# RWKV low-rank columns of the input projection as 128 and 64, and the preparation's low-rank products in turn

## The chip, the cores and the metric

One core of a Trainium2 chip runs the whole layer as one program. The metric is the time of one execution on the device in microseconds; three executions of the kernel before are given, and one of it was profiled.

## What is computed

A layer for 2048 latent tokens and 256 context tokens of width 1024: normalisation and modulation, a projection to the inputs of two token mixers (HGRN2 and RWKV-7, both scanned in two directions), their output projection, and a mixture of experts. The change touches the RWKV inputs alone. Cut to that:

```python
p = h @ w_in                       # the last 1728 of 4288 columns are RWKV's
# r, k, v: 512 columns each; lwf, lwb, la: 32 each; lg: 96
p = p + (p_nb - p) * mu            # p_nb: mean of the four neighbours on the grid
w_logit = stack(w0[0] + tanh(lwf) @ w_decay2[0], w0[1] + tanh(lwb) @ w_decay2[1])
a = sigmoid(a0 + la @ w_a2)
g = sigmoid(lg) @ w_g2
```

So besides r, k and v there are 3 x 32 low-rank columns for two decays and `a`, and 96 for the gate.

## The kernel before

All engines run programs written by hand and meet by semaphores. Stages follow each other with a barrier. Two of them matter here.

**The RWKV projection** (`rw_projection`) takes 9 groups of 256 tokens, the first being the context. A group is normalised by VectorE (with 1/sigma from GpSimd, `norm`), transposed by TensorE (`turn`, L805), modulated out of PSUM by ScalarE and VectorE into `hT`, and multiplied by the weights, which stay in SBUF (`products`, L823): 14 products of 8 matmuls each, with 128 or 96 weight columns as the stationary operand and 256 tokens moving. Products 0 to 11 are r, k and v, 12 holds the three low-rank inputs (96 columns), 13 the gate's (96). Even products go to one PSUM bank that VectorE evicts, odd ones to another that ScalarE evicts (L769, L714). Of the context group the products 0 to 3 and 13 are not computed (`dead`). Once both have evicted the last product, GpSimd issues the group's two stores to DRAM (L674), then the store of `hT` (L665), and then makes 1/sigma for the next group, so `norm` on GpSimd stands behind the stores. TensorE's order is: turn of group g+1, products of group g. Between the context group and the two that follow, matmuls for the modulation (L277) stand in.

**The HGRN projection and the RWKV preparation** (`hg_projection_and_prep`) share a stage. A group of 256 tokens has 16 HGRN products on TensorE (L1000, 256 tokens moving; L997, 512 columns moving) and two chunks of 128 tokens of RWKV preparation. On each engine the two streams are merged once, when the program is written: every step carries a time between 0 and 1 (the numbers behind `yield`), and `side_by_side` puts the steps in that order. Groups 1 to 6 run in a loop of two groups, the rest is unrolled. For a chunk, VectorE mixes the 14 column tiles of 128 (`shift`, in `mix`), ScalarE makes `tanh` of the two decay inputs (L1146) and `sigmoid` of the gate's (L1147), and TensorE multiplies the low-rank inputs (L1218): three products `i` of 4 matmuls each, with 32 rows of weights, on rows 0 to 31, 32 to 63 and 64 to 95, into three PSUM banks. Then comes the gate's product (L1223), the norm (L1228), and the turned v (L1232). ScalarE makes sigmoids of the three banks (L1157), copies gates (L1162) and v (L1166); VectorE goes on with `a` (L1306) and ends at the operands (L1339), which TensorE transposes (L1242). The helper `emptied` waits until a bank has been read.

## Time and profile before

| | us |
|---|---|
| runs | 4488.19, 4491.84, 4509.91 |
| median of the runs | 4491.84 |
| span of the profiled execution | 4487.5 |
| RWKV projection, up to 578 us: TensorE busy | 475.9 of 578 |
| HGRN projection and RWKV preparation, 578 to 1400 us: TensorE busy | 753.6 of 822 |
| scans, readout, experts and the end, from 1400 us | 3087 |

For the profiled execution the profile gives the span from the first to the last instruction; it lies 4.3 us below the median of the runs. PE is TensorE, PEld its weight loads, DVE VectorE, ACT ScalarE, POOL GpSimd and SP SyncE. A matmul in float32 appears as two records, and the length of a record goes beyond the start of the next one, so the pace is read from starts.

### The profile page before, as it was taken

The page shows a single profiled execution, that of the slowest core. Times are in us where ns is not written, and L with a number is a line of the kernel's source. Part 1 is how long each engine was busy: PE and PEld are TensorE (multiplying, and loading weights), DVE is VectorE, ACT ScalarE, POOL GpSimd, SP SyncE. Part 2 cuts the span into 40 slices and gives each one's busy share as a digit, 9 for nine tenths or more (in the row PEclk, how much of TensorE's full clock was granted, in tenths as well). Part 3 has the DMA queues.
Part 4 walks back from the last instruction along what each step waited for, and adds up shares of the span by engine and source line. Part 5 has one row for each costly group of instructions (what it writes and reads, how often), then busy time and mean ns, then how long its engine had stood idle before and what let it go on. Part 6 is the DMA issues. An engine that isn't in the chain of part 4 may idle for free. (4 is left out here: it accounts for less than half of the span.)

```text
span 4487.5 us, 104862 instructions
## 1 busy us (share of the span) xinstructions
PE 4020.4 (90%) x40634; PEld 2714.7 (60%) x40634; DVE 2103.7 (47%) x3818; ACT 1154.2 (26%) x2839; POOL 1208.9 (27%) x1508
## 2 busy tenths in 40 slices
PE   5999969999997899999999958785999999999987
PEld 3777847666765789888888834444333333433333
DVE  2111156777674566666666648884111111111116
ACT  1000034443443344344344423320000000000000
POOL 0000011111010354454554534433222222222220
PEclk9999989999998999999999979886999999999999
DMA  9521156556555433432443354433566999999987
GB/s 285 217 69 60 51 163 200 192 196 196 188 182 167 129 126 97 137 128 93 139 130 92 101 175 143 134 108 134 217 262 256 378 403 395 401 398 420 420 359 309
DMA packets 328746, 925.40 MB, mean 206 GB/s; under 512 B 73480, under 2 KB 170952, under 8 KB 279616
## 3 DMA queue, kind: packets, MB, share of 16 engines
q1 hardware_dynamic: 274544, 772.02, 48.0%
q0 software_dynamic: 46928, 131.38, 8.2%
q10 hardware_dynamic: 6912, 16.78, 1.0%
q8 instruction: 275, 4.51, 0.4%
q14 instruction: 87, 0.71, 0.0%
HBM read 969.46 MB, written 208.53 MB: 263 GB/s over the span
## 5 line engine op out<-in xcount | busy, mean ns | idle before, releaser
L2676 PE MATMUL exp_gate_up<-exp_w_gate,exp_rows_and_rowsT 128*64 128x512 f32 x1664 | 730.1, 595 | 13.8 <-DMA exp_w_up<-in_moe_w_up_dram 12.7
L2676 PE MATMUL exp_gate_up<-exp_w_up,exp_rows_and_rowsT 128*64 128x512 f32 x1664 | 730.6, 595 | 0.0
L2676 PEld LDWEIGHTS exp_gate_up<-exp_w_gate,exp_rows_and_rowsT 128*64 128x64 f32 x1664 | 227.3, 138 | 480.8 <-issue 480.8
L823 PE MATMUL rwp_product<-rwp_hT,rwp_w_rw 128*128 128x256 f32 (+1 forms) x1936 | 422.6, 381 | 0.3 <-DVEq L766 0.3
L2627 DVE TENSOR_TENSOR exp_hidden<-exp_hidden,exp_gate_up 64x512 f32<-64x512 f32 x104 | 71.9, 692 | 700.1 <-ACT exp_hidden L2608 689.7
L823 PEld LDWEIGHTS rwp_product<-rwp_hT,rwp_w_rw 128*128 128x128 f32 (+1 forms) x1936 | 362.8, 188 | 58.4 <-issue 0.7
L1000 PE MATMUL hgp_product<-hgp_hT,const_w_hg 128*128 128x256 f32 x1664 | 380.8, 384 | 12.8 <-DVEq L981 12.8
L2701 PE MATMUL exp_down<-exp_w_down,exp_hiddenT 128*64 128x512 f32 x1664 | 380.0, 597 | 3.7 <-issue 0.7
L1000 PEld LDWEIGHTS hgp_product<-hgp_hT,const_w_hg 128*128 128x128 f32 x1664 | 314.7, 192 | 65.7 <-DVEq L981 15.4
L2608 ACT ACTIVATE exp_hidden<-exp_gate_up 64x512 f32<-64x512 f32 x104 | 61.3, 589 | 952.4 <-PE exp_gate_up L2676 952.4
L2585 POOL DMA_INDIRECT s_yb<-exp_out,exp_row_slot x104 | 105.0, 1009 | 568.6 <-PE exp_rows_turned L2661 443.0
L470 POOL TENSOR_TENSOR hg_scaled_qk<-hg_qkf,hg_exponent 128x256 f32<-128x256 f32 x224 | 202.9, 906 | 204.2 <-ACT hg_exponent L437 166.7
L997 PE MATMUL hgp_product<-const_w_hg,hgp_hT 128*128 128x512 f32 x544 | 242.0, 600 | 1.8 <-DVEq L981 1.8
L2209 PE MATMUL read_projected<-read_w_out,read_mixT 128*128 128x512 f32 x512 | 233.4, 615 | 3.7 <-DVE read_w_out L2074 2.3
L2701 PEld LDWEIGHTS exp_down<-exp_w_down,exp_hiddenT 128*64 128x64 f32 x1664 | 123.3, 136 | 185.8 <-issue 181.0
L2676 PEld LDWEIGHTS exp_gate_up<-exp_w_up,exp_rows_and_rowsT 128*64 128x64 f32 x1664 | 227.2, 138 | 0.0
L1592 PE MATMUL rw_inverse_bank<-rw_inverse_turned,rw_A_rho_beta 64*64 64x64 f32 x5760 | 200.0, 225 | 20.9 <-issue 16.5
L1600 PE MATMUL rw_inverse_bank<-rw_inverse,rw_X 64*64 64x64 f32 x5760 | 198.9, 222 | 22.2 <-issue 18.6
L2639 DVE TENSOR_TENSOR exp_out<-exp_down,exp_out_gate 128x512 f32<-128x512 f32 x104 | 71.9, 692 | 306.0 <-PE exp_down L2701 306.0
L1592 PEld LDWEIGHTS rw_inverse_bank<-rw_inverse_turned,rw_A_rho_beta 64*64 64x64 f32 x5760 | 184.8, 139 | 31.7 <-issue 27.0
L1600 PEld LDWEIGHTS rw_inverse_bank<-rw_inverse,rw_X 64*64 64x64 f32 x5760 | 183.1, 137 | 33.6 <-issue 28.8
L546 DVE TENSOR_TENSOR hg_exponent<-hg_logf_sum 128x512 f32<-128x512 f32 x224 | 195.3, 872 | 0.0
(418 smaller groups left out, 7143.2 us busy)
## 6 DMA issues: line engine op xcount, KB each, us to landing
exp_w_gate<-in_moe_w_gate_dram SPq DMA_DIRECT2D x208, 1024.0 KB
exp_w_up<-in_moe_w_up_dram SPq DMA_DIRECT2D x208, 1024.0 KB
exp_w_down<-in_moe_w_down_dram SPq DMA_DIRECT2D x104, 2048.0 KB
s_rw_in<-prep_operands SPq DMA_DIRECT2D x72, 514.0 KB, 4.1
rw_operands<-s_rw_in SPq DMA_DIRECT2D x72, 514.0 KB, 8.0
hg_qkf<-s_hg_in SPq DMA_DIRECT2D x36, 768.0 KB, 9.4
rw_tokens<-s_rw_tm SPq DMA_DIRECT2D x144, 192.0 KB, 4.9
const_w_hg<-in_w_mod_dram SPq DMA_DIRECT2D x24, 1024.0 KB, 17.8
```

The costliest lines, as they stand in the source:

```text
L470: nc.gpsimd.tensor_tensor(zk, level_views(k, d, l)[1], dk, ALU.mult)
L546: nc.vector.tensor_tensor(v, bv, ref.broadcast_to(bv.shape), ALU.subtract).then_inc(s["diff_ready"], 1)
L823: mm = nc.tensor.matmul(mp[o % 2][0:width, 0:GROUP], w_in[:, k, c0 - 5 * D_HG:c0 - 5 * D_HG + width], hT[b][:, k, :], start=(k == 0), stop ...
L997: mm = nc.tensor.matmul(self.mp[o % 4][:], self.hT[b][:, k, j * P:(j + 1) * P], self.w[:, k, c0:c0 + D_HG], start=(k == 0), stop=(k == KD ...
L1000: mm = nc.tensor.matmul(self.mp[o % 4][:, 0:GROUP], self.w[:, k, c0:c0 + P], self.hT[b][:, k, :], start=(k == 0), stop=(k == KD - 1))
L1592: i = nc.tensor.matmul(self.pa[d][q, v, j, :], self.ar[u][d][q, v, j, 0, :], self.rT[d][q, v, j, :], start=True, stop=True)
L1600: i = nc.tensor.matmul(self.pa[d][q, v, j, :], self.x[d][q, v, j, :], self.r[u][d][q, v, j, :], start=True, stop=True)
L2209: mm = self.nc.tensor.matmul(self.py[j][:], self.mT[:, k, :], self.w_out[:, k, j * 512:(j + 1) * 512], start=(k == 0), stop=(k == KD - 1))
L2585: pool.indirect_dma_start(out=S["yb"].rearrange("r (c e) -> (r c) e", c=2), out_offset=bass.IndirectOffsetOnAxis(ap=slot[u][:, 0:1], axis= ...
L2627: nc.vector.tensor_tensor(hid[u][H], hid[u][H], pgu[u][H], ALU.mult).then_inc(s["hid_ready"], 1)
L2676: i = nc.tensor.matmul(pgu[u][q:q + BLK], xT[:, k, r * BLK:(r + 1) * BLK], w[r][:, k, :], start=(k == 0), stop=(k == KD - 1))
L2701: i = nc.tensor.matmul(pd[u][c * 64 + x:c * 64 + x + BLK], hT[u][:, k, x:x + BLK], wd[r][:, k, c * 512:(c + 1) * 512], start=(k == 0), sto ...
```

## The change

The low-rank columns are cut anew: product 12 now has 128 columns (the three low-rank inputs and the first 32 of the gate), product 13 has the other 64. Product 13 is computed as two products of 128 tokens each, in turn, the first into PSUM partitions 0 to 63, the second into 64 to 127 (`HALF`); ScalarE copies them out with two instructions. In the preparation the gate's input now lies in two tiles, so its sigmoid is two instructions and `g2` holds its last 64 rows first. The three low-rank products of a chunk are issued in turn: column tile t of all three, then t+1, and the waits for the three banks stand ahead of them all. Stores, loads and constants follow the new cut. The core of the diff:

```diff
-        outs = [(5 * D_HG + j * P, P) for j in range(12)] + [(5 * D_HG + 12 * P, GATE_LORA), (5 * D_HG + 12 * P + GATE_LORA, GATE_LORA)]
+        outs = [(5 * D_HG + j * P, P) for j in range(13)] + [(5 * D_HG + 13 * P, GATE_REST)]
...
-                    for lo, hi, rows in ((4, 12, P), (12, 13, GATE_LORA)) if ctx_group else ((0, 12, P), (12, 14, GATE_LORA)):
+                    for lo, hi, rows in ((4, 12, P), (12, 13, P)) if ctx_group else ((0, 13, P), (13, 14, GATE_REST)):
...
-                        width = outs[o][1]
-                        nc.scalar.activation(ro[b][0:width, o, :], mp[1][0:width, 0:GROUP], ACT.Copy).then_inc(s["act_freed"], 1)
+                        if o == NO - 1:
+                            for u in range(2):
+                                i = nc.scalar.activation(ro[b][0:GATE_REST, o, u * P:(u + 1) * P], mp[1][HALF[u], 0:P], ACT.Copy)
+                        else:
+                            i = nc.scalar.activation(ro[b][:, o, :], mp[1][:, 0:GROUP], ACT.Copy)
+                        i.then_inc(s["act_freed"], 1)
...
+                        c = slice(c0 - 5 * D_HG, c0 - 5 * D_HG + width)
                         for k in range(KD):
-                            mm = nc.tensor.matmul(mp[o % 2][0:width, 0:GROUP], w_in[:, k, c0 - 5 * D_HG:c0 - 5 * D_HG + width], hT[b][:, k, :],
-                                                  start=(k == 0), stop=(k == KD - 1))
+                            if o < NO - 1:
+                                mm = nc.tensor.matmul(mp[o % 2][:, 0:GROUP], w_in[:, k, c], hT[b][:, k, :], start=(k == 0), stop=(k == KD - 1))
+                                continue
+                            for u in range(2):
+                                mm = nc.tensor.matmul(mp[o % 2][HALF[u], 0:P], w_in[:, k, c], hT[b][:, k, u * P:(u + 1) * P],
+                                                      start=(k == 0), stop=(k == KD - 1))
...
-        sp.dma_start(self.g2[:], A["rw_w_g2"][0]).then_inc(s["consts"], 16)
+        sp.dma_start(self.g2[0:GATE_REST], A["rw_w_g2"][0, GATE_HEAD:]).then_inc(s["consts"], 16)
+        sp.dma_start(self.g2[GATE_REST:], A["rw_w_g2"][0, 0:GATE_HEAD]).then_inc(s["consts"], 16)
...
-        nc.scalar.activation(self.sg[:], mix[0:GATE_LORA, 13, :], ACT.Sigmoid).then_inc(s["siglora_done"], 1)
+        nc.scalar.activation(self.sg[0:GATE_REST], mix[0:GATE_REST, 13, :], ACT.Sigmoid)
+        nc.scalar.activation(self.sg[GATE_REST:], mix[3 * LORA:, 12, :], ACT.Sigmoid).then_inc(s["siglora_done"], 1)
...
         for i in range(3):
             emptied(i)
-            src = self.th[i * LORA:(i + 1) * LORA, :] if i < 2 else mix[2 * LORA:3 * LORA, 12, :]
-            pe.sem_inc(self.K["turns"], 1)
-            for t in range(NPAIR):
+        pe.sem_inc(self.K["turns"], 1)
+        for t in range(NPAIR):
+            for i in range(3):
+                src = self.th[i * LORA:(i + 1) * LORA, :] if i < 2 else mix[2 * LORA:3 * LORA, 12, :]
                 mm = nc.tensor.matmul(ps[i][:, t * P:(t + 1) * P], self.w2[i * LORA:(i + 1) * LORA, t * P:(t + 1) * P], src, start=True, stop=True)
-            mm.then_inc(s["filled"], 1)
+                if t == NPAIR - 1:
+                    mm.then_inc(s["filled"], 1)
```

On TensorE, at the end of a group in the loop of the RWKV projection (`rwp_product` are the PSUM banks, `rwp_turned` the next group's transposes), before:

```order
L292 REGISTER_ALU
L823 MATMUL rwp_product<-rwp_hT,rwp_w_rw 128x256 x16
L292 REGISTER_ALU
L823 MATMUL rwp_product<-rwp_hT,rwp_w_rw 96x256 x16
L800 ISA
L802 REGISTER_ALU
```

and now:

```order
L294 REGISTER_ALU
L830 MATMUL rwp_product<-rwp_hT,rwp_w_rw 128x256 x16
L294 REGISTER_ALU
L830 MATMUL rwp_product<-rwp_hT,rwp_w_rw 128x256 x8
L833 MATMUL rwp_product<-rwp_hT,rwp_w_rw 64x128 x16
L805 ISA
L807 REGISTER_ALU
```

Of the last 16 matmuls on 96 columns and 256 tokens, 8 are on 128 columns and 16 on 64 columns and 128 tokens; the transposes follow as before.

On TensorE, at the first chunk of a group in the loop of the preparation (`prep_tanh_w` holds the inputs of the two decays, `prep_mixed` that of `a`; the REGISTER_ALU and ISA rows are waits and counts), before:

```order
L1000 MATMUL hgp_product<-hgp_hT,const_w_hg 128x256 x8
L1209 ISA
L292 ISA
L1218 MATMUL prep_bank<-prep_tanh_w,prep_low_rank_w 128x128 x4
L292 REGISTER_ALU
L1218 MATMUL prep_bank<-prep_tanh_w,prep_low_rank_w 128x128 x4
L292 ISA
L1218 MATMUL prep_bank<-prep_mixed,prep_low_rank_w 128x128 x4
L292 REGISTER_ALU
L1223 MATMUL prep_bank<-prep_gate_w,prep_sig_gate 128x512
```

and now:

```order
L294 REGISTER_ALU
L294 ISA
L1230 MATMUL prep_bank<-prep_tanh_w,prep_low_rank_w 128x128 x2
L1230 MATMUL prep_bank<-prep_mixed,prep_low_rank_w 128x128
L1230 MATMUL prep_bank<-prep_tanh_w,prep_low_rank_w 128x128 x2
L1230 MATMUL prep_bank<-prep_mixed,prep_low_rank_w 128x128
L1230 MATMUL prep_bank<-prep_tanh_w,prep_low_rank_w 128x128 x2
L1230 MATMUL prep_bank<-prep_mixed,prep_low_rank_w 128x128
L1230 MATMUL prep_bank<-prep_tanh_w,prep_low_rank_w 128x128 x2
L1230 MATMUL prep_bank<-prep_mixed,prep_low_rank_w 128x128
L294 REGISTER_ALU
L1236 MATMUL prep_bank<-prep_gate_w,prep_sig_gate 128x512
```

The 12 matmuls stay together at the same place, but three row groups alternate, and the waits for the banks have moved ahead of them.

On ScalarE, at the second chunk of a group (first group, unrolled; `hgp_sig` belongs to the HGRN stream), before:

```order
L1146 ACTIVATE prep_tanh_w<-prep_mixed 64x128
L1147 ACTIVATE prep_sig_gate<-prep_mixed 96x128
L932 ACTIVATE hgp_sig<-hgp_product 128x256
L933 ACTIVATE hgp_sig<-hgp_product 128x256
L1157 ACTIVATE prep_decay_sig<-prep_bank,prep_columns 128x128 x8
```

and now:

```order
L1156 ACTIVATE prep_tanh_w<-prep_mixed 64x128
L1157 ACTIVATE prep_sig_gate<-prep_mixed 64x128
L1158 ACTIVATE prep_sig_gate<-prep_mixed 32x128
L942 ACTIVATE hgp_sig<-hgp_product 128x256
L943 ACTIVATE hgp_sig<-hgp_product 128x256
L1168 ACTIVATE prep_decay_sig<-prep_bank,prep_columns 128x128 x8
```

One more instruction stands between `tanh` and the sigmoids of the low-rank products.

## Rows read from the trace of the kernel before

**Rows 1.** Timeline of all engines at a group's end: start, us, engine, line, [idle<-releaser].

```profile
343.91 0.38 ACT L714 ACTIVATE rwp_rw_out<-rwp_product 96x256 f32<-96x256 f32 x1 [6.52 <-PE rwp_product L823]
344.96 1.72 POOL L674 DMA_DIRECT2D s_rw_lat<-rwp_rw_out  x2 [53.78 <-ACT rwp_rw_out L714]
...
348.04 1.69 DVE L746 TENSOR_SCALAR rwp_x<-rwp_x,rwp_mean_var,rwp_rstd 128x1024 f32<-128x1024 f32 x2 [4.04 <-POOL rwp_rstd L660]
...
349.09 3.65 PE L805 MATMUL rwp_turned<-const_ident,rwp_x 128*128 128x128 f32 x16 [5.22 <-DVE rwp_x L746]
```

**Rows 2.** Groups of instructions, shapes apart, on TensorE: xcount | busy us, mean ns | idle.

```profile
L823 PE MATMUL rwp_product<-rwp_hT,rwp_w_rw 128*128 128x256 f32 x1664 | 364.1, 381 | 0.3 <-DVEq L766 0.3
```

**Rows 3.** Windows: length, busy PE, PEld, DVE, ACT, POOL (xcount), PEclk, DMA share, GB/s.

```profile
578.00:1400.00 822.00, 753.57 (x3216) 533.87 (x3216) 559.13 (x802) 358.83 (x787) 91.84 (x178) 0.95 0.57 187
```

**Rows 4.** Timeline of TensorE in three groups of the preparation.

```profile
769.37 1.37 PE L1218 MATMUL prep_bank<-prep_tanh_w,prep_low_rank_w 32*128 32x128 f32 x13
...
771.56 1.13 PE L1223 MATMUL prep_bank<-prep_gate_w,prep_sig_gate 96*128 96x512 f32 x2
...
788.56 0.63 PE L1242 MATMUL prep_bank<-const_ident,prep_decay 128*128 128x128 f32 x4 [0.77 <-DVEq L1339]
...
810.39 1.34 PE L1218 MATMUL prep_bank<-prep_tanh_w,prep_low_rank_w 32*128 32x128 f32 x13 [1.26 <-ACT prep_tanh_w L1146]
...
825.86 0.63 PE L1242 MATMUL prep_bank<-const_ident,prep_decay 128*128 128x128 f32 x4 [0.57 <-DVEq L1339]
...
901.37 1.34 PE L1218 MATMUL prep_bank<-prep_tanh_w,prep_low_rank_w 32*128 32x128 f32 x13 [1.26 <-ACT prep_tanh_w L1146]
...
917.76 0.60 PE L1242 MATMUL prep_bank<-const_ident,prep_decay 128*128 128x128 f32 x4
...
1341.83 1.34 PE L1218 MATMUL prep_bank<-prep_tanh_w,prep_low_rank_w 32*128 32x128 f32 x13 [1.40 <-ACT prep_tanh_w L1146]
...
1359.90 0.60 PE L1242 MATMUL prep_bank<-const_ident,prep_decay 128*128 128x128 f32 x4
```

**Rows 5.** Window behind the low-rank products at 1341.83, columns as in rows 3.

```profile
1343.00:1350.00 7.00, 7.00 (x23) 3.84 (x22) 4.59 (x8) 4.97 (x15) 2.14 (x4) 0.56 0.51 186
```

**Rows 6.** Timeline of TensorE in the scans and in the expert stage.

```profile
1701.26 1.09 PE L519 MATMUL hg_out_psum<-hg_v,hg_scores 64*64 64x128 f32 x16
1702.28 1.09 PE L522 MATMUL hg_out_psum<-hg_v,hg_scores_across 128*64 128x128 f32 x8
...
3602.14 0.59 PE L2676 MATMUL exp_gate_up<-exp_w_gate,exp_rows_and_rowsT 128*64 128x512 f32 x1
3602.14 0.59 PE L2676 MATMUL exp_gate_up<-exp_w_up,exp_rows_and_rowsT 128*64 128x512 f32 x1
3602.57 0.59 PE L2676 MATMUL exp_gate_up<-exp_w_gate,exp_rows_and_rowsT 128*64 128x512 f32 x1
```

**Rows 7.** Timeline of ScalarE, then of VectorE, in one group of the preparation.

```profile
777.55 0.60 ACT L1166 ACTIVATE prep_v_tokens<-prep_bank 128x512 f32<-128x512 f32 x1 [3.30 <-PE prep_bank L1232]
...
809.84 0.31 ACT L1146 ACTIVATE prep_tanh_w<-prep_mixed 64x128 f32<-64x128 f32 x1 [7.30 <-DVEq L1283]
810.06 0.29 ACT L1147 ACTIVATE prep_sig_gate<-prep_mixed 96x128 f32<-96x128 f32 x1
...
811.55 2.18 ACT L1157 ACTIVATE prep_decay_sig<-prep_bank,prep_columns 128x128 f32<-128x128 f32 x8 [0.66 <-PE prep_bank L1218]
...
778.55 0.42 DVE L954 TENSOR_TENSOR hgp_q_out<-hgp_product,hgp_sig 128x256 f32<-128x256 f32 x1 [3.12 <-ACT hgp_sig L930]
...
814.88 0.69 DVE L1306 SCALAR_TENSOR_TENSOR prep_decay<-prep_a,prep_columns 128x512 f32<-128x512 f32 x1 [1.51 <-ACT prep_a L1157]
```

**Rows 8.** Timeline where the second low-rank product meets the third.

```profile
811.68 0.27 PE L1218 MATMUL prep_bank<-prep_mixed,prep_low_rank_w 32*128 32x128 f32 x1
...
811.68 0.27 PE L1218 MATMUL prep_bank<-prep_tanh_w,prep_low_rank_w 32*128 32x128 f32 x1
...
811.79 0.27 PE L1218 MATMUL prep_bank<-prep_mixed,prep_low_rank_w 32*128 32x128 f32 x1
```

More of the change, by code:

```diff
@@ L45 @@
 GATE_LORA = 96
+GATE_HEAD = P - 3 * LORA
+GATE_REST = GATE_LORA - GATE_HEAD
 D_IN = 5 * D_HG + 3 * D_RW + 3 * LORA + GATE_LORA
@@ L767, in outputs @@
                             continue
-                        width = outs[o][1]
-                        nc.vector.tensor_copy(ro[b][0:width, o, :], mp[0][0:width, 0:GROUP]).then_inc(s["dve_freed"], 1)
+                        nc.vector.tensor_copy(ro[b][:, o, :], mp[0][:, 0:GROUP]).then_inc(s["dve_freed"], 1)
                 def ahead(g, b, half, row):
@@ L1054, in consts @@
         A, s = self.A, self.s
-        sp.dma_start(self.mu[:, 0:12], A["rw_mu"][0, 0:12 * P].rearrange("(t p) -> p t", p=P)).then_inc(s["consts"], 16)
-        sp.dma_start(self.mu[0:GATE_LORA, 12:14], A["rw_mu"][0, 12 * P:].rearrange("(t p) -> p t", p=GATE_LORA)).then_inc(s["consts"], 16)
+        sp.dma_start(self.mu[:, 0:13], A["rw_mu"][0, 0:13 * P].rearrange("(t p) -> p t", p=P)).then_inc(s["consts"], 16)
+        sp.dma_start(self.mu[0:GATE_REST, 13:14], A["rw_mu"][0, 13 * P:].rearrange("(t p) -> p t", p=GATE_REST)).then_inc(s["consts"], 16)
         for j, src in enumerate((A["rw_w0"][0, 0], A["rw_w0"][0, 1], A["rw_a0"][0], A["rw_k_k"][0], A["rw_k_a"][0],
@@ L1062, in consts @@
         sp.dma_start(self.w2[2 * LORA:, :], A["rw_w_a2"][0]).then_inc(s["consts"], 16)
-        sp.dma_start(self.g2[:], A["rw_w_g2"][0]).then_inc(s["consts"], 16)
-    N_CONSTS = 16 * 12
+        sp.dma_start(self.g2[0:GATE_REST], A["rw_w_g2"][0, GATE_HEAD:]).then_inc(s["consts"], 16)
+        sp.dma_start(self.g2[GATE_REST:], A["rw_w_g2"][0, 0:GATE_HEAD]).then_inc(s["consts"], 16)
+    N_CONSTS = 16 * 13
     def step_of(self, q, d, c):
@@ L1077, in load @@
         ctx = isinstance(q, int) and q < 2
-        for lo, hi, rows in ((4, 12, P), (12, 13, GATE_LORA)) if ctx else ((0, 12, P), (12, 14, GATE_LORA)):
+        for lo, hi, rows in ((4, 12, P), (12, 13, P)) if ctx else ((0, 13, P), (13, 14, GATE_REST)):
             if ctx:
@@ L1123, in pool_start @@
         o.link(nc.gpsimd.memset(self.raw[:, 13, :], 0.0))
-        o.link(nc.gpsimd.memset(self.raw[GATE_LORA:, 12, :], 0.0))
-        o.link(nc.gpsimd.memset(self.mu[GATE_LORA:, 12:14], 0.0))
+        o.link(nc.gpsimd.memset(self.mu[GATE_REST:, 13:14], 0.0))
         o.link(nc.gpsimd.memset(self.pair[:], 0.0))
```

## The prediction

> **What bounds the kernel now.** I read the two stages that the change touches, each in the timeline, from the engine that is busiest back to what it waits for; nothing after them is edited, so a microsecond won at a stage's end should move all that follows.
>
> In the RWKV projection TensorE is the bound. ScalarE evicts every second product, and at 343.91 it waited 6.52 us for TensorE after an eviction of 0.38 [rows 1]: 6.90 us for two products of 8 matmuls over 256 tokens, 3.45 us each, here both of 96 columns. Those of 128 columns cost the same: 364.1 us for 1664 records, and a matmul in float32 shows as two, so 3.50 us for 16 records [rows 2], slow stretches included. Between groups stands one chain behind the last product: ScalarE evicts it, GpSimd, which waited 53.78 us for that eviction, issues the stores and then makes the next group's 1/sigma, VectorE waits 4.04 us for that, and TensorE sits idle 5.22 us until the normalised rows come [rows 1]. A shorter last product moves this whole chain forward.
>
> In the stage of the HGRN projection with the RWKV preparation TensorE is busy 753.6 of 822 us [rows 3], but who ends a wait changes along a group. A group has two chunks, and so two places with low-rank products. At the **first place** (769.37) TensorE comes without a wait, spends 2.19 us to the gate product at 771.56, and 19.19 us after its start waits 0.77 us for VectorE [rows 4]. At the **second** it waited 1.26 us for tanh, and what follows decides: at 810.39 the next wait on VectorE's operands (825.86) ends 15.47 us after the start and TensorE sat idle 0.57 us there, so VectorE's chain is the longer one; at 901.37 the same stretch is 16.39 us and at 1341.83 18.07 us, with no wait shown: there TensorE is the longer one [rows 4]. The difference is the clock: granted 0.56 on average (so mostly 1.2 instead of 2.4 GHz) from 1343 to 1350 us, right behind a wait of 1.40 us and the low-rank products [rows 4, 5].
>
> **Part 1: the columns as 128 and 64.** Product 12 grows from 96 to 128 columns at no price: the two forms cost the same [rows 1, 2]. Product 13 becomes 16 matmuls of 64 columns by 128 tokens, alternately in the two halves of the array's columns. Do the halves run together? In the expert stage a gate and an up record, each on 64 columns and 512 tokens, both start at 3602.14 and the next pair at 3602.57 [rows 6]: 0.43 us a pair, so 0.107 us for 128 tokens, and 16 pairs are 1.72 us. Nearest in size is the line of 16 records of 64x64 on 128 tokens, 1.02 us (1701.26 to 1702.28) [rows 6]; 32 such would be 2.04 us. 16 records by pairs should be 0.86 us, so 0.16 us is left over, which I take as paid once when the form of the tiles changes: 1.72 + 0.16 = 1.88 us. I take this value, since both rows then fit. Saved: 3.45 - 1.88 = 1.57 us, with ends 1.41 and 1.73.
>
> The Trainium skill, TensorEngine Tiling (Array Packing), Key Properties, speaks against this part: changing the tiling mode drains the engine. The 0.16 us above agrees with it in kind; without that rule the product would be 1.72 us and the saving some 1.3 us larger over eight groups.
>
> The eviction of product 13 becomes two instructions on ScalarE. Two small ones start 0.22 us apart (809.84, 810.06) [rows 7], so the last lands about 0.15 us later than one of 0.38 us [rows 1]. That is on the chain at the five boundaries with a turn right behind and at the stage's end: 6 x 0.15 = 0.9 us. VectorE's statistics don't become the next bound: it stood ready 4.04 us before GpSimd answered [rows 1]. The context group has no product 13. Stores and loads of the latent groups carry the same bytes in the same number of DMAs. On SyncE one constant load more and one with a third of the elements stand at the start of the preparation, ahead of the first rows it loads: set against each other at nothing, once.
> Part 1: 8 x 1.57 - 0.9 = **11.7 us** (ends 10.4 and 13.0).
>
> **Part 2: three low-rank products in turn.** 12 matmuls, 24 records, on 32 rows of the array each. Today the order is by product, and still the trace shows overlap where one product meets the next: a record of the second and one of the third both start at 811.68, and the third's next at 811.79 [rows 8]: 0.11 us a record in each of two row groups at the same time. With all three in turn 8 x 0.11 = 0.88 us plus about 0.2 us until the gate product starts is 1.08 us instead of 2.19: 1.1 us less. If only two ever run together it is 12 x 0.11 + 0.2 = 1.5 us: 0.7 less. I take 1.1: the row groups that overlap do so at their full pace. The waits for the three banks now all stand ahead of the first matmul; the last reader of any of them is VectorE's bonus copy, which stands ahead of the shift's end in VectorE's order, so it is done before tanh and the wait costs nothing.
>
> How much of this passes on? At the first place: TensorE goes on through a group product and the norm and turned v to ScalarE, which waited 3.30 us for exactly that (777.55); VectorE waits 3.12 us behind ScalarE (778.55) and is then close to gapless until the next tanh [rows 7]. So the 0.77 us wait and the second place come as much earlier: all 1.1 us, 8 times, **8.8 us**. In the first group the wait is on operands and nothing passes.
>
> At the second place the chain is another: ScalarE starts its sigmoids at 811.55, when the first low-rank product is whole, and runs twelve, and VectorE waits 1.51 us for the third set (814.88) [rows 7]. In turns the first product is whole after 8 steps as today, so this chain, and the 15.47 us, stay. Only what TensorE has beyond 15.47 can be won: nothing at the stretch of 15.47 (once), 0.9 us at those like 16.39 (four), the full 1.1 at those like 18.07 (three): **6.9 us**. What was a wait of 0.57 us grows to 1.7 where VectorE is late. ScalarE's sigmoid of the gate becomes two, 0.2 us more, hidden by its 0.66 us wait before 811.55 [rows 7]; without that cover it would be 0.2 us at 9 places, 1.8 us.
> Part 2: **15.7 us** (ends 5.6, with 0.7 at the first places alone, and 20.3, below).
>
> **Sum.** 11.7 + 15.7 = 27.4 us. The profiled execution's span is 4487.5 us and becomes 4460; the median of the runs lies 4.3 us above that span, so the forecast is 4491.8 - 27.4 = **4464 us**, 0.6% less.
>
> **Rivals.**
> (a) The clock stays up behind the second place, since a shorter stretch of low-rank work follows the wait. For: the first places, with no wait ahead, lead into no such stretch. Against: the wait of 1.26 us remains. Then each stretch falls to 15.47: 3 x 2.6 + 4 x 0.92 = 11.5 instead of 6.9, and the time is 4459.
> (b) The second place gives nothing, because ScalarE's chain starts a little later than today (row groups shared unevenly) and the 16.39 us stretches turn out bound by VectorE too: only 8.8 + 11.7 = 20.5 us, 4471.
> (c) The wait that grows at the operands (0.57 to 1.7 us) brings the lower clock there. Price: the 2.6 us between 18.07 and 15.47, eight times, 20.8 us. 4485.
> (d) The weight loads don't overlap. The low-rank records would each take 0.11 us one after the other: 24 x 0.11 + 0.2 = 2.84 us, 0.65 more than now at 16 places, 10.4 us lost against 11.7 won: 4490. Against it: two streams at 0.11 [rows 8]. The Trainium skill, TensorE: Matmul & The Clock Gate, LDWEIGHTS, has the rule that would lead here: a load of 32 rows takes as long as one of 128, since columns set it. The two streams agree with that length but not with loads that queue.
> (e) Slower: tiles run one at a time. Then a record of 128 tokens costs what those on one half alone cost, 8 records in 1.09 us at 1702.28, 0.136 us [rows 6]: product 13 is 32 x 0.136 = 4.36 us (0.91 over today, 8 times, 7.3) and the low-rank products 24 x 0.136 + 0.2 = 3.47 us (1.28 over, 16 times, 20.5), with 0.9 for the evictions 28.7 us: 4520. For product 13 it decides once a pair of records costs more than 3.45 / 16 = 0.216 us. Against it: pairs that start together [rows 6, 8].
>
> **How the numbers follow.** Forecast 0.46, (a) 0.16, (b) 0.16, (c) 0.10, (d) 0.06, (e) 0.06. The time is the forecast's, 4464. The best ends of both parts give 13.0 + 20.3 = 33.3 us, 4459; the worst without a rival 10.4 + 5.6 = 16 us, 4476. A median of three runs moves by several us by itself (the three lie 21.7 us apart), and with (c) inside 0.12 is left out: range 4452 to 4486. About 0.5%, 22 us, is what a measurement of this kernel can tell from no change; the forecast lies only 5 us beyond. Below 4469: four fifths of the forecast, nearly all of (a), a third of (b): 0.58. Above 4514: most of (e): 0.04. Between: 0.38.
>
> **What would show it.** Product 13 at 1.9 us between its first record and its eviction's start, with two halves starting together; the turn's idle time still near 5.2 us. Low-rank records starting three at a time, 1.1 us to the gate product at either place. At the first place 18.1 us from start to operands and a wait still near 0.8; at the second a wait of up to 1.7 us, and no stretch of 18.07 unless the clock is lower longer. The forecast fails if those waits take up more than the second place's share, if low-rank records start one by one, or if the granted clock falls behind the longer wait.

## The result

The changed kernel takes 4452.75 us (median of 4 runs, 4445.66 to 4458.4), the kernel before beside it 4490.01. The ratio is 0.9905, with a 95% interval of 0.9883 to 0.9926; on the 4491.84 us that the prediction started from this is 4449 us. So it is faster, as forecast (4464), but by 0.95% and not by 0.6%, and 3 us below the lower end of the range. The span of the profiled execution went from 4487.5 to 4451.8 us, 35.7 us less where the sum had 27.4.

Where the 35.7 us lie is read from starts in each trace: the first low-rank product, the low-rank products of every chunk, and the fifth group of matmuls into `rw_inverse_bank` at the head of the scans (1416.09 us before, 1379.72 after), here called the fifth inverse product, behind which nothing is edited. The back edge of a loop is the jump from its end to its start.

| stretch | sum | measured |
|---|---|---|
| RWKV projection, up to the first low-rank product (600.31, now 589.74) | 11.7 | 10.6 |
| nine stretches from a first place to the second place of its group | 8.8 | 7.5 |
| nine stretches from a second place on, at the back edges of the loop | 0 | 6.3 |
| the same, the rest of them | 6.9 | 12.0 |
| behind the fifth inverse product | 0 | -0.7 |

The projection did what was said. In the timeline of the kernel after at a group's end (start, us, engine, line, idle time before it and what released it; answers [rows 1]):

```profile
336.20 1.97 PE L833 MATMUL rwp_product<-rwp_hT,rwp_w_rw 128*64 128x128 f32 x32
338.22 0.55 ACT L717 ACTIVATE rwp_rw_out<-rwp_product 64x128 f32<-64x128 f32 x2 [4.98 <-PE rwp_product L833]
...
339.44 1.79 POOL L676 DMA_DIRECT2D s_rw_lat<-rwp_rw_out  x2 [51.88 <-ACT rwp_rw_out L717]
341.23 0.58 POOL L667 DMA_DIRECT2D s_hT<-rwp_hT  x1
341.83 1.45 POOL L662 TENSOR_TENSOR rwp_rstd<-rwp_mean_var,const_minus_half 128x1 f32<-128x1 f32 x2
342.43 1.69 DVE L752 TENSOR_SCALAR rwp_x<-rwp_x,rwp_mean_var,rwp_rstd 128x1024 f32<-128x1024 f32 x2 [2.58 <-POOL rwp_rstd L662]
343.49 3.65 PE L810 MATMUL rwp_turned<-const_ident,rwp_x 128*128 128x128 f32 x16 [5.32 <-DVE rwp_x L752]
```

ScalarE waits 4.98 us for the last product instead of 6.52, and the chain behind it is the same one: TensorE sits idle 5.32 us where it was 5.22.

In the preparation, TensorE's timeline of the kernel after, at one first place and three second places (answers [rows 4]):

```profile
754.44 0.38 PE L1230 MATMUL prep_bank<-prep_tanh_w,prep_low_rank_w 32*128 32x128 f32 x2
754.46 0.37 PE L1230 MATMUL prep_bank<-prep_mixed,prep_low_rank_w 32*128 32x128 f32 x1
...
755.54 1.12 PE L1236 MATMUL prep_bank<-prep_gate_w,prep_sig_gate 96*128 96x512 f32 x2
...
772.46 0.63 PE L1255 MATMUL prep_bank<-const_ident,prep_decay 128*128 128x128 f32 x4 [0.68 <-DVEq L1352]
...
794.46 0.38 PE L1230 MATMUL prep_bank<-prep_tanh_w,prep_low_rank_w 32*128 32x128 f32 x2 [1.35 <-ACT prep_tanh_w L1156]
...
810.04 0.60 PE L1255 MATMUL prep_bank<-const_ident,prep_decay 128*128 128x128 f32 x4
...
880.66 0.38 PE L1230 MATMUL prep_bank<-prep_tanh_w,prep_low_rank_w 32*128 32x128 f32 x2 [1.35 <-ACT prep_tanh_w L1156]
...
896.16 0.63 PE L1255 MATMUL prep_bank<-const_ident,prep_decay 128*128 128x128 f32 x4 [1.07 <-DVEq L1352]
...
1308.33 0.38 PE L1230 MATMUL prep_bank<-prep_tanh_w,prep_low_rank_w 32*128 32x128 f32 x2 [1.40 <-ACT prep_tanh_w L1156]
...
1323.35 0.63 PE L1255 MATMUL prep_bank<-const_ident,prep_decay 128*128 128x128 f32 x4 [0.53 <-DVEq L1352]
```

Three products start together, the gate product stands 1.10 us behind the first (2.19 before), and the first place reaches its operands after 18.02 us with a wait of 0.68. At the second places the stretch is 15.50 us at 880.66, 15.58 at 794.46 and 15.02 at 1308.33; at the same three places before it was 16.39, 15.47 and 18.07 [rows 4]. None behind a wait is above 15.63 us. The clock goes with it: here are the windows behind two of those places, which begin 1.1 us behind the first low-rank record (length, busy time of each engine, mean granted clock of TensorE, DMA share, GB/s; answers [rows 5]).

```profile
1309.40:1316.40 7.00, 6.76 (x21) 3.00 (x19) 4.87 (x8) 6.71 (x17) 2.13 (x4) 1.00 0.52 186
...
795.60:802.60 7.00, 6.92 (x17) 3.27 (x16) 4.74 (x8) 6.31 (x17) 2.16 (x4) 0.76 1.06 352
```

From here on a window is the seven microseconds that begin 2 us behind the first low-rank record of a second place. The first group stands apart, because its second place has no wait. The windows of the eight places with a wait had before mean clocks of 0.54, 1.00, 0.76, 0.76, 0.76, 0.76, 0.52 and 0.51; after, 1.00 six times and 0.76 twice.

The other gain stands at the back edge of the loop over pairs of groups. TensorE's timeline before had there

```profile
855.00 5.40 PE L1000 MATMUL hgp_product<-hgp_hT,const_w_hg 128*128 128x256 f32 x16 [2.22 <-DVEq L981]
```

and the kernel after has

```profile
836.78 3.62 PE L1010 MATMUL hgp_product<-hgp_hT,const_w_hg 128*128 128x256 f32 x16
```

The wait of 2.22 us is gone, and so is the slow pace of the 16 records behind it. At 1034.23 there was a second such wait of 1.84 us. In the table of DMA queues (packets, MB, share) the line with the transfers of instruction code differs, before:

```profile
q8 instruction: 275, 4.51, 0.4%
```

and after:

```profile
q8 instruction: 257, 4.21, 0.4%
```

### The profile page after: what moved, and what is told of

It is laid out like the page before. It is cut to its first block and busy times, and to the rows that moved or that the text cites. A ratio compares the mean times of both kernels' runs of the same rounds, so it can differ in the third digit from the quotient of the medians.

```text
span 4451.8 us, 105113 instructions
## 1 busy us (share of the span) xinstructions
PE 3978.8 (89%) x40762; PEld 2681.3 (60%) x40762; DVE 2104.5 (47%) x3818; ACT 1159.2 (26%) x2865; POOL 1203.9 (27%) x1507
## 5 line engine op out<-in xcount | busy, mean ns | idle before, releaser
L830 PE MATMUL rwp_product<-rwp_hT,rwp_w_rw 128*128 128x256 f32 x1808 | 395.2, 381 | 0.3 <-DVEq L772 0.3
L830 PEld LDWEIGHTS rwp_product<-rwp_hT,rwp_w_rw 128*128 128x128 f32 x1808 | 346.0, 192 | 48.0 <-issue 0.9
L1613 PE MATMUL rw_inverse_bank<-rw_inverse,rw_X 64*64 64x64 f32 x5760 | 199.2, 223 | 17.1 <-issue 13.9
```

The source lines that it names most:

```text
L830: mm = nc.tensor.matmul(mp[o % 2][:, 0:GROUP], w_in[:, k, c], hT[b][:, k, :], start=(k == 0), stop=(k == KD - 1))
L1613: i = nc.tensor.matmul(self.pa[d][q, v, j, :], self.x[d][q, v, j, :], self.r[u][d][q, v, j, :], start=True, stop=True)
```

## The experiments

Each kernel was compared with the kernel before on the same chip. Since the stages behind the preparation vary by themselves (from the fifth inverse product to the end it was 3057 to 3076 us in the thirteen traces), a stage is judged by its own starts first, and "preparation" is the time from the first low-rank product to the fifth inverse product: 815.8 us before, 790.0 after.

### The changed kernel again

> The changed kernel once more, to see which of its surprises repeat. Two gains were larger in its first trace than the prediction's terms: the operands behind every second place of a pair of groups stand 15.0 to 15.6 us behind the low-rank products, where the sum had taken them to stay at 15.5 to 18.1 less 0.9 on average, and the two waits of TensorE of 2.22 and 1.84 us at the back edge of the loop over pairs (each followed by slow products) were gone. Theory A (both belong to the kernel): the granted clock stays at 1.0 in at least six of the nine 7-us windows behind the second places, no wait over 1.5 us at the back edges, span 4451 +- 6, ratio 0.990. Theory B (one lucky execution): two or more windows near 0.5 again, or a wait over 1.5 us at a back edge, span above 4458.

4452.14 us, ratio 0.9915 (0.9897 to 0.9933). First low-rank product at 589.71, preparation 790.1 us, seven of nine windows at 1.00 and two at 0.76 and 0.77, no wait of TensorE over 0.6 us at the back edges. Theory A: both surprises belong to the kernel.

### One part at a time

```diff
         for i in range(3):
             emptied(i)
-            src = self.th[i * LORA:(i + 1) * LORA, :] if i < 2 else mix[2 * LORA:3 * LORA, 12, :]
-            pe.sem_inc(self.K["turns"], 1)
-            for t in range(NPAIR):
+        pe.sem_inc(self.K["turns"], 1)
+        for t in range(NPAIR):
+            for i in range(3):
+                src = self.th[i * LORA:(i + 1) * LORA, :] if i < 2 else mix[2 * LORA:3 * LORA, 12, :]
...
```

applied to the kernel before (the in-turn order alone), and the reverse of it applied to the changed kernel (the re-cut alone).

> The kernel before with the low-rank products in turn and nothing else: the columns stay cut as 128 x 12, 96 and 96. Theory A (the second places gain because TensorE is busy in 32 rows for 1.1 us and not for 2.2): RWKV projection as before, the preparation stage shorter by 25 us as in the changed kernel, with the clock up behind the second places; span 4462, ratio 0.9943. Rival (the rest of the second places' gain comes with the re-cut, whose shorter projection shifts the stage or whose added weight and activation steps change what meets what): the stage is shorter by the 16 us of the prediction, the windows behind the second places stay at 0.5 to 0.8; span 4472, ratio 0.9965.

> The changed kernel with its low-rank products product by product, as before: the re-cut alone. Theory A: RWKV projection shorter by 11.3 us as in the changed kernel, the preparation stage as in the kernel before but for 0.7 us of one more weight load ahead of it; gate products 2.19 us behind the first low-rank product, operands at the second places 15.5 to 18.1 us behind it with granted clocks of 0.5 to 0.8; span 4477, ratio 0.9975. Rival (the re-cut brings the clock or the back edges their gain): operands at the second places 15.5 to 16.0, no wait over 1.5 us at the back edges; span 4465, ratio 0.995.

In turn alone: ratio 0.9958 (0.9944 to 0.9972). The preparation fell to 793.1 us, 22.7 less, with one window of the eight at 0.76 and none lower. The forecast of 25 us assumed the back edges too, but their waits stayed. TensorE's timeline of that kernel:

```profile
852.07 3.50 PE L1000 MATMUL hgp_product<-hgp_hT,const_w_hg 128*128 128x256 f32 x15 [1.65 <-issue]
```

Its releaser is "issue": TensorE waited for nothing that the profile shows. The first low-rank product stood at 602.64, 2.3 us later than before, and 5.0 us more lie behind the fifth inverse product, where nothing was edited, so the whole gained less than its stage.

The re-cut alone: ratio 0.9952 (0.9934 to 0.9970), more than the 11 us it was given. First low-rank product at 590.76, and the preparation is 809.6 us, 6.2 shorter: the waits at the back edges are gone (257 transfers), as the rival said, but the clocks are not mended, as theory A said. Five of eight windows are at 0.76 or lower, three of them at 0.52 to 0.57. One of these windows, and TensorE's timeline at a back edge:

```profile
715.80:722.80 7.00, 7.00 (x14) 3.41 (x14) 4.46 (x8) 4.73 (x13) 2.17 (x4) 0.53 1.07 378
...
848.00 3.62 PE L1010 MATMUL hgp_product<-hgp_hT,const_w_hg 128*128 128x256 f32 x16
```

So each part brings one of the two surprises.

### What keeps the clock up

Three more orders, all on the changed kernel: the twelve products one product after the other behind the three waits; the twelve in turn, issued twice; and two in turn, the third behind them.

```diff
-        for t in range(NPAIR):
-            for i in range(3):
-                src = self.th[i * LORA:(i + 1) * LORA, :] if i < 2 else mix[2 * LORA:3 * LORA, 12, :]
+        for i in range(3):
+            src = self.th[i * LORA:(i + 1) * LORA, :] if i < 2 else mix[2 * LORA:3 * LORA, 12, :]
+            for t in range(NPAIR):
...
```
```diff
-        for t in range(NPAIR):
-            for i in range(3):
...
+        for again in range(2):
+            for t in range(NPAIR):
+                for i in range(3):
...
```
```diff
-        for t in range(NPAIR):
-            for i in range(3):
...
+        for i, t in [(i, t) for t in range(NPAIR) for i in range(2)] + [(2, t) for t in range(NPAIR)]:
...
```

> The changed kernel with its three waits ahead and one instruction on the turns, as it has them, but the twelve low-rank products in the order of before (four of the first product, four of the second, four of the third). Theory A (what counts is three row groups at work together): as the re-cut alone, gate at 2.19 us, second places throttled, span 4477. Rival (fewer instructions between the products, or the waits in front, bring the gain): gate below 2.0 us, or second places at 15.5 with the clock up although the gate stays at 2.19; span below 4465.

> The changed kernel with the twelve low-rank products in turn issued twice over (the second time into the same places, with the same values): three row groups at work together as in the changed kernel, but for 2.2 us as in the order of before; the gate product should stand 2.18 us behind the first of them. It takes 18 x 1.08 = 19 us more by itself. In three executions of the in-turn kernels all 24 second places in the loop and behind it kept the clock, in three of the product-by-product kernels 7 of 24 did. Theory A1 (what brings the clock down is how long TensorE runs in 32 rows behind its wait of 1.3 us): the clock falls again, operands at the second places at 15.5 to 19, mixed, with at least three of eight throttled; span 4452 + 19 + 8 = 4479. Theory A2 (what brings it down is that one row group works at a time, however long): all second places keep the clock, operands there at 15.5 to 16.6, none above 17.0; span 4471.

> The changed kernel with only the first two low-rank products in turn and the third behind them: gate product at some 1.6 us, between 1.10 and 2.19. First places lose 0.5 us each against the changed kernel. Theory A1 and A2 both put it between the two kernels: the second places throttled more rarely than in the order of before (17 of 24) and more often than with three in turn (none of 24); if none of eight is, the step from two row groups to three is not needed for the clock and the span is 4462; if three or more are, 4470.

The old order with the waits ahead, ratio 0.9942 (0.9924 to 0.9959), TensorE's timeline at a second place:

```profile
801.28 1.59 PE L1230 MATMUL prep_bank<-prep_tanh_w,prep_low_rank_w 32*128 32x128 f32 x13 [1.35 <-ACT prep_tanh_w L1156]
...
804.46 2.08 PE L1235 MATMUL prep_bank<-prep_gate_w,prep_sig_gate 96*128 96x512 f32 x2
...
819.29 0.60 PE L1254 MATMUL prep_bank<-const_ident,prep_decay 128*128 128x128 f32 x4
```

and its window:

```profile
803.30:810.30 7.00, 7.00 (x19) 3.88 (x18) 3.83 (x6) 4.08 (x13) 2.16 (x4) 0.59 1.07 381
```

Here the clock had fallen within the low-rank products already (3.18 us to the gate product instead of 2.19), and the stretch is 18.01 us. Two of its eight windows were at 0.53 and 0.59, two at 0.76, four at 1.00. The waits and the number of instructions are thus not the cause. The span of 4461.1 would have fitted the rival, though its conditions are not met: 6 us of its gain lie behind the fifth inverse product.

In turn, twice, ratio 0.9955 (0.9938 to 0.9973), the same view:

```profile
803.12 0.38 PE L1231 MATMUL prep_bank<-prep_tanh_w,prep_low_rank_w 32*128 32x128 f32 x2 [1.38 <-ACT prep_tanh_w L1156]
...
805.11 1.13 PE L1237 MATMUL prep_bank<-prep_gate_w,prep_sig_gate 96*128 96x512 f32 x2
...
819.48 0.63 PE L1256 MATMUL prep_bank<-const_ident,prep_decay 128*128 128x128 f32 x4 [1.04 <-DVEq L1353]
```

and its window:

```profile
805.10:812.10 7.00, 6.78 (x21) 3.00 (x19) 3.87 (x6) 6.62 (x17) 2.16 (x4) 1.00 1.07 381
```

TensorE works in 32-row products for 1.99 us behind a wait of 1.38, nearly as long as the 2.16 of the old order, and all eight windows stand at 1.00; the eight stretches are 16.36 (six) and 15.92, 0.9 us above those of the changed kernel, just what the second round costs. The span is 4470.5, forecast 4471 under A2. So it is not the length of the low-rank work that decides whether the clock falls, as rival (a) of the prediction had it, but whether its row groups work one at a time or together. Why the one lets the clock fall is not shown. Over the three kernels with the old order (before, the re-cut alone, this one) 16 of 24 windows were below 1.00, half of them at 0.51 to 0.59. (The expectation counted 17; one stretch was missed.) In the changed kernel's two traces and the in-turn order alone it was 5 of 24, all at 0.76 or 0.77; the expectations, which went by the length of the stretch, counted none of 24. Over all eight traces of kernels that issue three row groups in turn and once, those of the sections below included, it was 10 of 64, none lower than 0.76.

Two in turn, ratio 0.9910 (0.9885 to 0.9935), the same view:

```profile
968.30 0.82 PE L1229 MATMUL prep_bank<-prep_tanh_w,prep_low_rank_w 32*128 32x128 f32 x10 [1.35 <-ACT prep_tanh_w L1156]
...
969.95 1.99 PE L1235 MATMUL prep_bank<-prep_gate_w,prep_sig_gate 96*128 96x512 f32 x2
...
984.22 0.60 PE L1254 MATMUL prep_bank<-const_ident,prep_decay 128*128 128x128 f32 x4
```

It stands between: gate at 1.65 us, five of eight windows at 0.76 to 0.78, none lower, those stretches 15.92 us. The preparation is 795.9 us, 5.9 above the changed kernel. The 4470 that the expectation gave to three or more low windows is wrong: a window at 0.76 costs only 0.45 us here, because TensorE has a wait of 1.04 for VectorE's operands to spend first.

### The back edges

To the in-turn order alone, and to the changed kernel:

```diff
             def _(pe):
+                for _ in range(128):
+                    pe.sem_inc(K["turns"], 1)
                 group_rounds(pe, lambda g, b: side_by_side(h.pe(pe, g, b), itertools.chain(*halves(p.pe, pe, g))))
```

> The kernel before with the low-rank products in turn (no re-cut), and 128 semaphore instructions on TensorE ahead of the preparation stage, where TensorE waits 33 us anyway. The kernels with the columns cut as before (the kernel before, and the in-turn order alone) show 275 and 274 transfers of instruction code of 16 KB and TensorE's waits of 1.65 to 2.22 us at two back edges of the loop over pairs; the three with the re-cut show 257 and no such wait. The re-cut gives TensorE about that many more instructions ahead of the loop. Theory C (what counts is where the loop lies in the stream of instructions): 257 transfers, no wait of TensorE over 1 us at a back edge, the preparation stage from its first low-rank product to the third inverse product 790 us instead of 793, span 4469. Rival (the re-cut's own work takes the waits away): 274 transfers, two waits of 1.6 to 2.1 us, 793 us.

> The changed kernel with 128 semaphore instructions on TensorE ahead of the preparation stage, where TensorE waits 34 us anyway: the converse of the shifted in-turn kernel, in which the same instructions took TensorE's two waits at the back edges away (1.65 and 2.03 us) and brought the transfers of instruction code from 274 to 257. Theory C (what counts is where the loop lies in the stream of instructions, in steps of the 16 KB that one such transfer has): a further shift can bring the waits back; then 270 or more transfers, a wait of TensorE of 1.5 us or more at one or two back edges, span 4456 to 4460. Rival (the 128 instructions help by themselves, or any shift does): 257 transfers, no such wait, 4452.

In turn, shifted: ratio 0.9934 (0.9914 to 0.9955) against 0.9958 without the shift; the intervals overlap, so the stage itself has to decide. 257 transfers and no wait of TensorE at the back edge; its timeline there:

```profile
849.05 3.62 PE L1000 MATMUL hgp_product<-hgp_hT,const_w_hg 128*128 128x256 f32 x16
```

The preparation is 788.3 us instead of 793.1 (the expectation says the third inverse product; its 793 is the time to the fifth). The changed kernel, shifted: ratio 0.9940 (0.9921 to 0.9959), 275 transfers, and TensorE's timeline has the wait again:

```profile
838.28 3.50 PE L1010 MATMUL hgp_product<-hgp_hT,const_w_hg 128*128 128x256 f32 x15 [1.86 <-issue]
```

and one of 1.68 us at 1011.96; the preparation is 793.0 us, 3 longer, the span 4457.7. When the code arrives fits too. In the kernel before, the queue of instruction code has one packet between 850 and 853 us (packets, MB, share). It starts at 852.3, and TensorE's wait of 2.22 us runs from 852.8 to 855.0:

```profile
q8 instruction: 1, 0.02, 2.4%
```

In each of the four kernels with the waits (before, the in-turn order alone, the changed kernel shifted, and the one with product 13 whole, below) such a packet starts 5.9 to 8.0 us ahead of the first place's low-rank products at both back edges; in the others but one there is none in the 24 us ahead of them. The same 128 instructions, executed in an idle stretch, take the waits away from one kernel and bring them to the other: what counts is where the loop lies in TensorE's stream of instructions. The re-cut moved it, since product 13 is 16 matmuls and not 8, and so the place was lucky. (The exception is the kernel with the low-rank products twice: it has 276 transfers, with packets near both back edges, and no such wait. A transfer alone is not enough.)

### Product 13 without its halves

```diff
-                            for u in range(2):
-                                mm = nc.tensor.matmul(mp[o % 2][HALF[u], 0:P], w_in[:, k, c], hT[b][:, k, u * P:(u + 1) * P],
-                                                      start=(k == 0), stop=(k == KD - 1))
+                            mm = nc.tensor.matmul(mp[o % 2][0:width, 0:GROUP], w_in[:, k, c], hT[b][:, k, :], start=(k == 0), stop=(k == KD - 1))
```

> The changed kernel with its product of 64 columns as 8 matmuls over all 256 tokens and one eviction, instead of 16 of 128 tokens in two column halves: this part of the change alone undone. If a matmul's time goes by its tokens and the halves do run together, the product takes 3.45 us again instead of 1.90, the eviction chain behind it is 0.2 us shorter, so the first low-rank product comes 8 x 1.55 - 6 x 0.2 = 11 us later, at 601, the preparation stage behind it is as in the changed kernel (790 us to the fifth inverse product), span 4463, ratio 0.9935. Rival (64 columns are cheaper by themselves): the product takes under 3 us, first low-rank product before 598, span under 4460.

Ratio 0.9958 (0.9945 to 0.9971). Groups of instructions by form, over 150 to 600 us: a record of 64 columns costs what one of 128 does, as [rows 2] let expect.

```profile
L825 PE MATMUL rwp_product<-rwp_hT,rwp_w_rw 128*128 128x256 f32 x1507 | 331.2, 383 | 0.0
L825 PE MATMUL rwp_product<-rwp_hT,rwp_w_rw 128*64 128x256 f32 x128 | 29.3, 382 | 0.0
```

The last product takes its full time again, and the five group periods from the fourth turn on sum to 293.3 us, in the changed kernel 283.7: 1.9 us a group, 1.4 of it expected (1.55 less the 0.2 of the evictions). The first low-rank product comes at 606.6, 16.9 us later instead of 11; 4.4 us of that are there before the fourth turn, of which one product explains 1.4 (that start moves between 173.7 and 179.1 us in the thirteen traces). The waits at the back edges are back too, with 274 transfers: without the added matmuls the loop lies where it did. TensorE's timeline at the first of them (the second is 1.80 us):

```profile
858.31 3.50 PE L1001 MATMUL hgp_product<-hgp_hT,const_w_hg 128*128 128x256 f32 x15 [1.88 <-issue]
```

### Two versions that go on from here

The rows at a group's end show a chain that nobody needs: GpSimd issues stores before it makes the deviation for which VectorE and then TensorE wait. One kernel puts the deviation first; the other goes on from it and puts VectorE's statistics and scaling of a group between evictions two groups earlier.

```diff
+                turned(0, 0)
+                turned(1, 1)
                 stores(0, 0)
...
+                        turned(2 * i + 2 + b, b)
                         stores(2 * i + 1 + b, 1 - b)
```
```diff
                         nc.vector.tensor_copy(ro[b][:, o, :], mp[0][:, 0:GROUP]).then_inc(s["dve_freed"], 1)
+                        if then is not None and o == 2:
+                            o_.g, o_.k = then, 0
+                            norm(then, b)
+                        if then is not None and o == 6:
+                            scale(then, b)
...
```

VectorE's loop is reordered to match. Here `turned` holds the wait for `hT`, its store and `norm(g + 1)`; `stores` what is left.

> The changed kernel with GpSimd's share of the RWKV projection in another order: the store of a group's turned tokens and the inverse deviation of the next group stand ahead of the store of the products of the group before, instead of behind it. In the changed kernel VectorE waits 2.58 us for the deviation, because GpSimd issues two stores of 1.79 us and one of 0.58 first, and TensorE's idle time between two groups is 5.3 us. Expected: that idle time 2.4 to 2.9 us shorter at the six or seven places between groups, the projection 15 us shorter, ratio to the kernel before 0.987; rival: the wait moves on to the stores or to ScalarE's evictions (2.2 us of them stand behind the last product) and the idle time falls by under 1 us a place, ratio 0.990.

> The kernel with GpSimd's deviation ahead of the stores, and VectorE's part of it moved too: from the fifth group on, the statistics of a group's rows and their scaling stand between the evictions of the products of two groups before (statistics behind the second of VectorE's seven, scaling behind the fourth), instead of behind the last. In the kernel it is made from TensorE is idle 3.1 to 3.2 us ahead of the turn of each group and runs the turn and what follows for 7 us at a mean granted clock of 0.6 to 0.76. Expected: no idle time over 0.5 us at the last five turns, the clock up there, a group period of 49 to 50 us instead of 53.6, the projection some 25 us shorter than in that kernel and 40 us shorter than in the changed kernel; span 4410, ratio 0.982. Rival: TensorE then waits for VectorE's evictions, since its two banks are 3.45 us apart and the statistics take 3.4 us, so half of it comes back: period 51 to 52, span 4422, ratio 0.9845.

The first: 4433.53 us, ratio 0.9866 (0.9842 to 0.9891). Timeline of all engines at a group's end:

```profile
331.35 1.97 PE L839 MATMUL rwp_product<-rwp_hT,rwp_w_rw 128*64 128x128 f32 x32
...
334.79 1.44 POOL L662 TENSOR_TENSOR rwp_rstd<-rwp_mean_var,const_minus_half 128x1 f32<-128x1 f32 x2 [46.19 <-DVE rwp_mean_var L753]
...
335.38 2.27 DVE L758 TENSOR_SCALAR rwp_x<-rwp_x,rwp_mean_var,rwp_rstd 128x1024 f32<-128x1024 f32 x2 [0.38 <-POOL rwp_rstd L662]
335.94 1.82 POOL L678 DMA_DIRECT2D s_rw_lat<-rwp_rw_out  x2
336.44 1.06 PE L816 MATMUL rwp_turned<-const_ident,rwp_x 128*128 128x128 f32 x8 [3.12 <-DVE rwp_x L758]
```

TensorE is idle 3.12 us instead of 5.32, VectorE waits 0.38 instead of 2.58, and the first low-rank product comes 17.1 us earlier, at 572.68.

The second: 4407.37 us, ratio 0.9824 (0.9810 to 0.9837). TensorE's timeline there, with no idle time before the turn:

```profile
271.12 1.97 PE L854 MATMUL rwp_product<-rwp_hT,rwp_w_rw 128*64 128x128 f32 x32
...
273.02 1.97 PE L831 MATMUL rwp_turned<-const_ident,rwp_x 128*128 128x128 f32 x16
```

and the window behind it:

```profile
273.00:280.00 7.00, 7.00 (x42) 6.37 (x41) 3.07 (x9) 3.44 (x10) 2.37 (x3) 1.00 0.54 164
```

The turn takes 1.97 us instead of 3.65, the group period is 48.69 us, and the first low-rank product comes at 548.66, 41 us earlier than in the changed kernel; 40 were expected. The rival, evictions that come late, did not appear. The span is 4396.1 us, 14 below the forecast, since the stages behind the fifth inverse product are 15 us shorter than in the changed kernel; nothing was changed there, and no cause was looked for. The profiled execution is also the fastest of five, and their median, 4407.37 us, lies close to the 4410 expected.

## Why the prediction was right and where it was wrong

**Part 1, right.** The step from 3.45 to 1.88 us is confirmed by starts: 271.12 to 273.02, 1.90 us, in the last kernel, where the turn follows without a wait. The pace of pairs in [rows 6] carried over to 128 tokens: the pairs start 0.109 us apart in the trace, and 0.18 us stand over the 1.72 forecast for the pairs. The Trainium skill, TensorEngine Tiling (Array Packing), Key Properties, says that a change of the tiling mode drains the engine; the 0.18 us agree with it in kind. The sum left a part out: in the kernel after, the first record of product 13 starts 0.31 us behind the last of product 12, whose own records stand 0.216 us apart, so 0.09 us more go ahead of it, 0.7 us over eight groups. TensorE's last work of the stage ended 11.2 us earlier (11.7 forecast, 10.4 to 13.0; the upper end adds up to 12.9). One pair of traces does not settle that to a microsecond: the first low-rank product stands at 600.3, 602.6 and 603.0 us in the three traces with the old columns, and at 588.7 to 592.3 in the seven that have the new ones and an otherwise unedited projection. The wait ahead of it grew from 33.28 to 33.95 us. That this is the constants' extra load, set at nothing, is not shown: the in-turn order alone, which has the old loads, waits 33.85.

**Part 2, first places, right.** 1.10 us instead of 2.19, forecast 1.08, all three row groups at work; the wait of 0.77 became 0.68, and the second place came 0.7 to 1.1 us earlier in seven of eight cases. In one it didn't: at 1018.72 TensorE waits 0.76 us for VectorE, which had stood idle 6.7 us without a releaser behind the back edge. With 0.7 us of the first group, set at nothing, the first places gave 7.5 us instead of 8.8.

**Part 2, second places, wrong in size.** The step that failed is the 6.9 us, "nothing at the stretch of 15.47 (once), 0.9 us at those like 16.39 (four), the full 1.1 at those like 18.07 (three)". It left the clock as it was and took only the shorter work off. The three stretches of 18.07 gave 2.6 to 3.0 us each, 8.5 in place of 3.3; those of 16.39 gave 0.9, as forecast. That is rival (a), priced at 11.5 and given 0.16; measured 12.0. Its result was right and its reason not: it put it down to a shorter stretch of low-rank work, but with the same work done twice the clock stayed up too. What the rows of before could have said: in [rows 4] the stretch differs by 2.6 us between places with the same instructions, so the clock falls there at some places and not at others, and an edit of just those instructions should not be expected to leave it alone.

**The back edges, not seen.** 6.3 us, a sixth of the gain, come from waits that the sum never mentions and so put at nothing. They were in the trace of before, one line each, 2.22 and 1.84 us, on the engine that bounds the stage. They went because matmuls were added in an earlier stage, which is no property of the change that one could claim for it: 128 more instructions brought the waits back.

**The rivals.** (b) is out, since second places gave the most. (c) did not come: TensorE's wait for the operands grew from 0.57 to 1.04 us, not to 1.7, and the clock was 1.00 in the seven microseconds behind it; what a wait of 1.7 us would do was not seen. (d) and (e) are out by records that start three at a time (754.44, 754.46) and by product 13. The price of (e) was misread: 0.136 us is the length of the line divided by its records, and the records of that line start 0.109 us apart, so the same sum, an estimate, gives some 4503 and not 4520.

**The range.** It allowed 4452 to 4486. The best ends of both parts, 33.3 us, already hold rival (a); the traces' 35.7 us without the back edges' 6.3 are 29.4 and lie inside. What carried the time out of the range is the term that was not read. The times alone would not settle it: the interval of the ratio is 4439 to 4459 us on the same footing, and the changed kernel measured again (0.9915) comes to 4454, inside the range. The sign, and more than 0.5%, came out as the likeliest case.

## What to carry to other kernels

Where the same instructions take different times at different places of a stage, look at the granted clock there first, and price an edit of the instructions ahead of it with the clock at either level. Products on few rows are worth issuing in turn over the row groups not only for their own time: here 8.5 of the 19.5 us that this gave came from the three places where the clock had fallen behind them. And before pricing an edit, list every wait of the engine that bounds the stage; the largest gain of this study (41 us) was an idle time of 5.3 us that stood in the first rows that were read.

## What the runs showed of the hardware

- Behind a wait of 1.0 to 1.4 us, low-rank products one row group at a time left a mean granted clock below 1.00 in 16 of 24 windows, eight of them at 0.51 to 0.59 (TensorE mostly at 1.2 GHz instead of 2.4); two row groups in turn did so in five of eight, three in 10 of 64, none below 0.76, and three for twice as long (1.99 us) in none of eight. Why it falls at some places and not at others with the same instructions stays open.
- 128 instructions in an idle stretch ahead of a loop made waits of 1.65 to 2.03 us at its back edge vanish (transfers of code 274 to 257) or appear (257 to 275). They are named "issue", or after another engine's queue, in the list of waits.
- The turn of 16 records takes 3.65 us behind an idle time of 5.3 us and 1.97 without one.
